# A decoder step with gathered experts: each dot of the first three streams waits for the end of the VectorE operation ahead of it

### What does this kernel compute?

```python
idx = ...                                            # (tokens, 8 heads x 16 best): 128 experts per token
g = softmax(top_s)                                   # their gates
def block(args):                                     # 128 tokens at a time
    tb, ib, gb = args
    ue = jnp.take(peer_u, ib, axis=0)                # one row of 1024 per token and expert
    a = jax.nn.gelu(jnp.einsum('td,ted->te', tb, ue))
    ve = jnp.take(peer_v, ib, axis=0)
    return jnp.einsum('te,ted->td', gb * a, ve)
x = x + peer(rmsnorm(x))
```

### Which lines change?

A function `let_others_in` is called ahead of every dot, except in the last stream. It lets VectorE wait until the operation issued ahead of the dot in the stream has ended: the sum, where the previous step had one on VectorE, by the count of sums so far; else the previous dot. Nothing else is changed.

```diff
-            mine, seen, steps = owned("dve"), [], [0]
+            mine, seen, steps, sums = owned("dve"), [], [0], [0]
+
+            def let_others_in(m):
+
+
+                if m - 1 - LAG in dve_turn:
+                    dve.wait_ge(v_on_dve, sums[0])
+                elif m:
+                    dve.wait_ge(u_read, m)
...
                 dve.wait_ge(u_in[m % NU], 16 * (m // NU + 1))
+                if not streams_last(q):
+                    let_others_in(m)
                 rows = normed(q)
...
                                          in1=base, op0=ALU.mult, op1=ALU.add).then_inc(v_on_dve, 1)
+                sums[0] += 1
                 if m in tile_last:
```

### Where does the old version spend its time?

The page is one execution under the profiler, slowest core; times in us unless marked ns, Lnnn a source line. Parts: engine busy times, 40 slices in busy tenths (PEclk is TensorE's granted clock), DMA queues, the critical chain, the costliest instruction groups (busy, mean ns, idle before and its releaser), DMA issues. The chain is left out here.

```text
span 4328.1 us, 36432 instructions
## 1 busy us (share of the span) xinstructions
PE 3416.7 (79%) x11024; PEld 2030.9 (47%) x11024; DVE 3003.2 (69%) x5947; ACT 936.9 (22%) x2741; POOL 2661.9 (62%) x2318
## 2 busy tenths in 40 slices
PE   9999989999889688785767879888789565555655
PEld 6866636675545235663344437664545222222211
DVE  2110578977768777887786789987777867676666
ACT  1001231121323221122122320221322212211111
POOL 0000375677666777787676686777567666666665
PEclk9999999899999899887888989898889888878777
DMA  5344699999999999999999989999999899999998
GB/s 196 129 159 146 252 343 341 385 397 376 382 385 403 329 345 398 402 405 408 408 399 387 376 313 401 400 404 369 384 386 364 329 380 357 379 377 373 368 377 323
DMA packets 461419, 1518.67 MB, mean 351 GB/s; under 512 B 41125, under 2 KB 45541, under 8 KB 461225
## 3 DMA queue, kind: packets, MB, share of 16 engines
q0 software_dynamic: 331776, 1208.11, 72.5%
q1 hardware_dynamic: 129448, 308.25, 19.0%
HBM read 1508.97 MB, written 7.23 MB: 350 GB/s over the span
## 5 line engine op out<-in xcount | busy, mean ns | idle before, releaser
L836 POOL DMA_INDIRECT urow<-in_peer_u_dram,idx x1152 | 1372.2, 1191 | 1149.5 <-DVE idx L1570 481.9
L836 POOL DMA_INDIRECT vrow<-in_peer_v_dram,idx x1152 | 1287.5, 1118 | 497.0 <-issue 339.1
L893 PE MATMUL ps<-vrow,diag 128*128 128x512 f32 x1804 | 1024.2, 708 | 513.4 <-DMA vrow<-in_peer_v_dram,idx 384.5
L918 PE MATMUL ps<-RH,W 128*128 128x256 f32 (+1 forms) x4608 | 1172.7, 415 | 101.1 <-DVE RH L1725 42.7
L1445 DVE CUSTOM_DVE_ANT_0 urow<-urow,T 128x1024 f32<-128x1024 f32 x768 | 937.5, 1223 | 260.7 <-DMA urow<-in_peer_u_dram,idx 222.0
L918 PEld LDWEIGHTS ps<-RH,W 128*128 128x128 f32 x4608 | 895.1, 195 | 379.5 <-issue 52.4
L893 PEld LDWEIGHTS ps<-vrow,diag 128*128 128x128 f32 x1804 | 370.6, 220 | 1120.4 <-issue 1040.6
L1461 DVE SCALAR_TENSOR_TENSOR X<-vrow,wts,X 128x1024 f32<-128x1024 f32 x580 | 746.1, 1286 | 136.0 <-issue 124.3
L1445 DVE CUSTOM_DVE_ANT_0 urow<-urow,ps 128x1024 f32<-128x1024 f32 x320 | 387.4, 1218 | 221.1 <-DMA urow<-in_peer_u_dram,idx 158.7
L1209 ACT ACTIVATE gel<-dots 128x4 f32<-128x4 f32 x288 | 59.0, 205 | 2066.9 <-DVE dots L1445 1538.6
L937 PE MATMUL ps<-W,RB 128*128 128x512 f32 (+1 forms) x576 | 256.9, 607 | 5.0 <-DVE RB L1848 4.7
(11 more groups left out here) (246 smaller groups left out, 2287.0 us busy)
## 6 DMA issues: line engine op xcount, KB each, us to landing
W<-in_w_in_dram SPq DMA_DIRECT2D x56, 2048.0 KB
W<-in_w_pq_dram SPq DMA_DIRECT2D x16, 2048.0 KB
urow<-in_peer_u_dram,idx POOLq DMA_INDIRECT x1152
vrow<-in_peer_v_dram,idx POOLq DMA_INDIRECT x1152
W<-in_w_a_out_dram SPq DMA_DIRECT2D x8, 2048.0 KB
W<-in_w_b_out_dram SPq DMA_DIRECT2D x8, 2048.0 KB
W<-in_w_mix_o_dram SPq DMA_DIRECT2D x8, 2048.0 KB
W<-in_w_xq_dram SPq DMA_DIRECT2D x8, 2048.0 KB
```

The costliest lines, as they stand in the source:

```text
L836: return pool.indirect_dma_start(ring[:, slot, :], None, table, bass.IndirectOffsetOnAxis(ap=idx[:, q % TSLOT, e:e + 1], axis=0))
L893: o = pe.matmul(ps[:, bank + b, :], diag[:, pe_turn[m] % NDIAG, :], vrow[:, m % NV, b * 512:(b + 1) * 512], start=m in pe_first, stop=m in ...
L918: m = pe.matmul(pf(name), slot(u)[:, k, c % BLK * P:c % BLK * P + P], src[:, k, 0:ncols(name[0] % 2)], start=(k == 0), stop=(k == KC - 1))
```

### What were the times without the change?

| | us |
|---|---|
| median of 3 runs | 4332.51 |
| lowest and highest run | 4323.5, 4337.28 |
| the profiled execution's own time | 4329.81 |
| its span in the profile | 4328.1 |
| PE busy | 3416.7 (79%) |
| VectorE (DVE) busy | 3003.2 (69%) |
| GpSimd (POOL) busy | 2661.9 (62%) |
| 1152 gathers of `urow`, mean 1.191 us | 1372.2 |
| 1152 gathers of `vrow`, mean 1.118 us | 1287.5 |
| 768 dots against `T` in SBUF, mean 1.223 us | 937.5 |
| 580 sums onto `X` on VectorE, mean 1.286 us | 746.1 |

### What was predicted before the run?

The prediction took the first three streams to be bound by the gathers, with DMA setting the pace. Saving 28 us of stalls and paying 10 us for waits gave about -18 us: 4315 us, 4280 to 4345 in 8 cases of 10.

### What happened to the run time?

Run time went up by 1.4%.

| | us |
|---|---|
| before, median of 8 runs | 4329.75 (4323.17 to 4337.28) |
| after, median of 8 runs | 4389.17 (4378.59 to 4401.37) |
| ratio, 95% interval | 1.0137 [1.0120, 1.0154] |
| span of the profiled execution after | 4372.9 (before 4328.1) |

A forecast was written before the change was run, and what follows sets the result against it.

The forecast's parts named there:

- the gathers are kept out while VectorE runs without a gap: First three streams: during gapless dots and sums one GpSimd gather lasts 14.05 us, normally about 0.94 us; breaks let gathers in.
- three stretches of 262, 96 and 230 GB/s: DMA rates during GpSimd stalls of 14.0, 10.8 and 12.0 us, said to lose 18 us together against 400 GB/s.
- The gap was put at 0.04 us: At each awaited dot, the next operation starts 0.04 us after its predecessor's end, assumed enough for the gather to get in.
- the 28 us put on the stalls: Gather stalls in the first three streams: 18 us from three long ones plus shorter ones, about 28 us to be saved.
- The first stall: GpSimd gather stall of 14.0 us at a DMA rate of 262 GB/s, claimed to lose 4.8 us.
- the three long stalls: GpSimd gather stalls of 14.0, 10.8 and 12.0 us, claimed to lose 4.8, 8.2 and 5.1 us.
- some ten: Shorter gather stalls of 3 to 4 us each, estimated to lose 1 us each.
- a dot pays 0.11 us: VectorE's wait at each dot that finds its rows ready costs 0.11 us; over all 832 dots, 92 us.
- some 10 us of it on the path: A tenth to an eighth of the 92 us for all dots, about 10 us, delays the kernel, since DMA sets the pace.
- the strongest way to a slower kernel: Gap too short for GpSimd, a third of dots pay 0.11 us: 4363 us; slower by over 0.3% got chance 0.17.

### Why was the prediction wrong?

The main cause: two stretches of the streams, 146 of 832 picks, make the whole loss of 1.37% (59 us). Without the wait there the kernel took 1.0004 times the time of before. In these stretches the wait lets GpSimd issue gathers densely and without a break, and TensorE then issues its trunk work late: sixteen matmuls took 17.6 us instead of 3.67. VectorE waits for TensorE at the attention's scores, to which it first came no later than before: 31.7 us where it was 7.4 us. Over the streams these waits grew from 20.9 to 81.9 us. The dots behind that point, and the gathers that need their buffers, wait with it. With every wait kept and the gathers thinned out in these two stretches alone (two small GpSimd operations ahead of each), sixteen matmuls took 3.67 us again and the loss shrank from 1.37% to 0.51%.

The prediction, step by step:

- That the gathers are kept out while VectorE runs without a gap, and that a gap lets them in: right. The longest gather fell from 14.05 to 4.04 us, and three stretches of 262, 96 and 230 GB/s rose to 408, 278 and 410. The gap was put at 0.04 us and measured 0.14 us. The Trainium skill, "SBUF — State Buffer", section "SBUF: two separate sides", says that VectorE and GpSimd share a port pair that one holds for a whole instruction. The trace fits this, since the gather of 14.05 us ended only after the run of dots and sums did; that it waited for this port pair, no run here shows.
- That the 28 us put on the stalls come off the time: this step failed. It took bytes moved earlier for time saved, and weighed no path through the trunk. The first stall gave 7.7 us (pick 160), and within 15 picks the stream had given back more than that. The streams run beside a trunk, and VectorE walks both in one order, so a stream that is ahead only reaches the trunk's next result sooner. Even where the waits did no harm, outside the two stretches, they gained nothing that can be measured (1.0004). The 28 us were also counted high: beside the three long stalls the trace has seven gathers of 3.2 to 4.4 us, not some ten.
- That a dot pays 0.11 us, some 10 us of it on the path: mis-sized per dot, 0.23 us (2.58 instead of 2.35 us from dot to dot). Within the two stretches 67 steps that had no gap before now take about 2.58 us. At 0.23 us each that is 15 us, an estimate, of the 22 us (0.51%) left once the gathers are thinned. The operations that thin them lie in that remainder too, so it is a bound and not a measurement of the price.
- That the strongest way to a slower kernel is a gap too short, with the stalls staying, at 4363 us: the kernel became slower by another way. The gap was long enough, and the freed gathers were the harm. That a faster GpSimd could hold up the trunk's work in TensorE was not weighed.

That the price alone is not the cause shows most plainly where it was made small: with a short operation ahead of each dot instead of the wait, a gapless step rose by 0.06 us, 14 us in all, and the kernel lost 116 us, with TensorE trickling in the same way. And with thin gathers in all of the first three streams, waits in place, TensorE's unexplained gaps (idle times of over 0.4 us that end without a visible reason) went from 78 to 2 us. That kernel was slower still (1.0405), because thin gathers then bind the stream: density hurts the trunk, its lack hurts the stream.

What stays open is why TensorE issues late under dense gathers. It is not the total DMA rate: at 410 GB/s of gathers and weights by halves it ran at full pace. Nor is it that gathers alone fill the DMA engines: at 410 GB/s of gathers alone it ran without a gap both early in such a run, at 1064 us, and at 1077 us, when GpSimd had just stopped issuing. In the trace the delay ends 0.6 to 3.1 us after the last gather instruction, which points to the issuing; no run tests this alone. Gaps of 0.6 to 1.2 us also occur, fewer, while gathers and weights share the DMA engines (1209 to 1216 us). With four rows in flight the wait still raised the gaps from 32 to 89 us, at other picks. And not each gap costs time: with the wait left out of the two stretches, 62 us of gaps remain without a loss, presumably since only those ahead of a wait of VectorE for TensorE count.

### What carries over to other kernels?

Freeing an engine that is off the critical path pays only if what it then triggers does not delay the work that is on it: ask what its faster issue will fill, and which wait ends last there. Lay the two traces side by side by a running count (here the picks) before costing a mechanism per instruction; a loss that comes in three jumps is not a price per step. And look at where such a change acts before judging it as a whole: here two stretches made the whole loss, and everywhere else the waits neither cost nor gained anything measurable (1.0004).

### What did the runs show of the hardware?

- In long unbroken runs of indirect gathers (409 GB/s, nothing else on the DMA engines) TensorE's matmuls started 1.4 or 2.1 us apart (two or three times 0.70 us) with nothing visible to wait for, and its results reached ScalarE 12.65 and 19.12 us after ScalarE had gone idle. With the gathers thinned the same sixteen matmuls took 3.67 us. The kernel before shows a weaker case (39 us of such gaps).
- TensorE was back without a gap 0.6 to 3.1 us after GpSimd's last gather instruction in four of four such places, while gathers still moved 408 and 410 GB/s in the two windows shown. Full DMA engines alone did not delay it.
- Waiting for the end of the operation ahead (128x1024 floats) cost VectorE 0.23 us for each dot in a gapless run, not the 0.11 us read off the convolution's small operations.
- A VectorE operation of 0.17 us on 8 elements between sum and dot, without a wait for the sum, let gathers in as well: the mean gather of `urow` fell from 1191 to 1120 ns, though single gathers of up to 13.5 us remained.
- Four instead of six gathered rows of each kind in flight, without the wait, cost 2.7% (4467.93 us against 4345.94 us).
